# Activation tables loaded by hand, three tiles together behind each norm, and another order in the front of a two-layer trunk

## Chip, cores and metric

The kernel runs on all 8 cores of one Trainium2 chip, one program with different data for each. The time is that of the device, in microseconds, of the slowest core; the profile is of one execution on that core.

## What is computed

Two layers, float32, sequence 1024, width 1024. Layer 0 mixes tokens by sliding-window attention (16 query heads, 2 key heads), layer 1 by a gated linear recurrence; each mixer is followed by a gated FFN with a convolution of three taps. The reference, cut:

```python
c_act = silu(c)
for i in range(2):
    mod = c_act @ ada_w[i] + ada_b[i]
    sh1, sc1, g1, sh2, sc2, g2 = split(mod, 6)
    h = rmsnorm(x, norm1_w[i]) * (1.0 + sc1) + sh1
    y = sliding_window_attention(h, ...) if i == 0 else hgrn2(h, ...)
    x = x + g1 * y
    h = rmsnorm(x, norm2_w[i]) * (1.0 + sc2) + sh2
    x = x + g2 * conv_ffn(h, ffn_w_in[i], ffn_conv_w[i], ffn_conv_b[i], ffn_w_out[i])
return rmsnorm(x, final_norm_w)
```

The recurrence uses `f = lb + (1 - lb) * sigmoid(fl)`, `log f`, a running sum G of it, `exp` of differences of G, `silu` of q and of the gate, and an rmsnorm over each head of its output.

## The kernel before

**Data.** Each core computes 128 rows of the sequence, and halo rows before them: 320 columns in the first norm, 256 in the attention output and first FFN, 130 or 128 at the end. Activations lie transposed: partitions are 128 of the 1024 features, so x is 8 tiles k of [128, columns]. All engines run their own queue, written out by hand and tied by semaphores.

**Weights.** They are 190 tiles of [128, 8, 128] (512 KB), in the order of their use: T_K, T_V, T_Q.., T_AO.. (attention output), T_FFN0.., T_F.. (recurrence, the forget gate f), T_RV, T_RQ, T_G, T_RO.. (recurrence output), T_FFN1... SyncE loads them in this order (`stream_sync`). Up to T_RQ each tile is split in a high and a low part (ScalarE `hi_to` L378, VectorE or, for every fourth, GpSimd `split_lo` L383), four tiles ahead, and a product of one tile is 24 matmuls: 8 k times hi*hi, hi*lo, lo*hi (`product`, L414). From T_RQ on a product is plain float32 (`product_full`, L423), which the trace shows as 16 entries.

**Modulation.** The matrix ada_w comes in units of 1 MB through a ring of four buffers. The first eight units (chunks 0 and 1, shift and scale of the first norm) are used in the front: for each block b of two k, TensorE multiplies unit 2b and 2b+1 (`block_pe`, L565), VectorE copies the rows (`block_copy`, L574), TensorE sums them to columns (`block_sum`, L579), VectorE adds bias and makes the gain (`block_finish`, L588, L593). Later chunks are summed on VectorE (`sum_unit`, L496 and L498) between the steps of the FFNs and of the recurrence output (`sum_at`).

**Front.** SyncE issues vec, x in two halves, identity, units 0 and 1, positions, the valid mask, weight tiles 0 to 2, then units 2 to 7, each from unit 4 on behind the use of its slot. ScalarE loads tables (an automatic load ahead of each function that the current set lacks), applies silu to c, exp to the lower bound, a logarithm of one element to preload its table (`load_log_table`, L321), and squares x; TensorE totals the squares (L662). VectorE waits for the positions, makes the angles of the rotation (L866 to L874), then the key bias (L884), then for each block copies both units' rows, finishes both and applies the norm to two k (`dve_apply`: scaled L710; ScalarE adds the shift to make in_hi L680, VectorE in_lo L692). TensorE runs, per block: unit 2b, the products of block b-1 with the first three weight tiles (`front_products`, L927), unit 2b+1, both sums.

**Norms.** Each norm is: ScalarE squares 8 tiles, TensorE totals them, ScalarE `Ln` (L668), `Exp` with scale -0.5 (L670), VectorE and ScalarE make the 8 input tiles k in turn. TensorE starts the first weight tile's product with a wait for each k, and the other tiles behind it. At the recurrence's output the wait is for groups of three heads (`rec_out_ready`, L1768).

**FFN.** For each of 22 f: two up products into banks (2f, 2f+1) mod 4, taps of the convolution on ScalarE (L1333) and VectorE (L1375, L1377), silu (L1347), product (L1396), and two steps later the down product (L1289, L1294) into eight sums.

**Recurrence.** Eight f products with a sigmoid each (L1606), logarithms (L1576, L1577), v products (L432), q products and gate products (L423) beside levels of decay (exp L1585, L1586; matmuls L1510; collected by VectorE L1683), then silu of q and gate (L1625, L1629), the head norm (L1633, L1636, L1641) and the output y (L1766, L1768).

## Time and profile before

| | us |
|---|---|
| median of 3 runs | 672.94 |
| lowest, highest | 654.41, 697.45 |
| the profiled execution: its time | 656.69 |
| its span on the slowest core (from 645.6 to 655.1 over the cores) | 655.1 |
| TensorE matmul busy | 584.6 (89%) |
| VectorE busy | 432.2 (66%) |
| ScalarE busy | 291.4 (44%) |
| GpSimd busy | 77.7 (12%) |
| moved by DMA | 153.40 MB, mean 234 GB/s |

Times within the profile count from the first instruction of the slowest core. PE is TensorE, PEld its weight loads, DVE VectorE, ACT ScalarE, POOL GpSimd, SPq the SyncE queue that issues transfers. PEclk is the clock granted to TensorE as a share of 2.4 GHz; 0.50 is 1.2 GHz. The span falls in: front to about 58 us, attention to 120, its output to 148, first FFN to 360, recurrence to 490, its output to 514, second FFN to 640, final norm and stores.

### The profile page before, as it was taken

The page shows a single profiled execution, that of the slowest core. Times are in us where ns is not written, and L with a number is a line of the kernel's source. Part 1 is how long each engine was busy: PE and PEld are TensorE (multiplying, and loading weights), DVE is VectorE, ACT ScalarE, POOL GpSimd, SP SyncE. Part 2 cuts the span into 40 slices and gives each one's busy share as a digit, 9 for nine tenths or more (in the row PEclk, how much of TensorE's full clock was granted, in tenths as well). Part 3 has the DMA queues.
Part 4 walks back from the last instruction along what each step waited for, and adds up shares of the span by engine and source line. Part 5 has one row for each costly group of instructions (what it writes and reads, how often), then busy time and mean ns, then how long its engine had stood idle before and what let it go on. Part 6 is the DMA issues. An engine that isn't in the chain of part 4 may idle for free.

```text
span 655.1 us, 12088 instructions; the slowest of 8 cores (645.6 to 655.1 us)
## 1 busy us (share of the span) xinstructions
PE 584.6 (89%) x4930; PEld 554.8 (85%) x4930; DVE 432.2 (66%) x783; ACT 291.4 (44%) x553; POOL 77.7 (12%) x47
## 2 busy tenths in 40 slices
PE   3488898997999999999999799779979799999992
PEld 2267675886999999999998799779979799999992
DVE  0757886337998998989975657838956544633332
ACT  5514665525655445454566779612441232212222
POOL 1001331111112123213131022000000000000000
PEclk9698899996999999999999699979978799999997
DMA  8989876595798888895464152596945989998801
GB/s 243 339 253 318 266 251 194 175 319 182 211 306 282 270 282 230 265 304 192 162 201 161 55 170 99 165 319 207 351 180 186 336 271 328 336 318 297 304 5 37
DMA packets 36398, 153.40 MB, mean 234 GB/s; under 512 B 3952, under 2 KB 5488, under 8 KB 30192
## 3 DMA queue, kind: packets, MB, share of 16 engines
q1 hardware_dynamic: 36336, 152.57, 71.4%
q8 instruction: 40, 0.66, 0.4%
q14 instruction: 22, 0.18, 0.1%
HBM read 152.03 MB, written 0.52 MB: 233 GB/s over the span
## 4 chain that ended last, share of the span: by engine, by line
PE 59%; DVE 22%; ACT 7%; DMA 5%; issue 5%; SPq 0%; POOL 0%; DVEq 0%; ACTq 0%
PE ps L414 19%; PE ps L423 16%; PE ps L1294 6%; PE ps L1289 6%; DVE ada_acc L498 5%; DVE w_hi_lo L383 3%; DMA v_windows<-in_pos_win 2%; DMA w_raw<-in_w 2%; PE ps L927 2%; ACT w_hi_lo L378 2%; PE ps L662 2%; PE ps L512 2%; PE ps L527 1%; DVE AT L1683 1%; PE ps L432 1%
## 5 line engine op out<-in xcount | busy, mean ns | idle before, releaser
L414 PE MATMUL ps<-in_hi_lo,w_hi_lo 128*128 128x256 f32 x1416 | 185.6, 292 | 8.5 <-DVE in_hi_lo L692 4.3
L414 PEld LDWEIGHTS ps<-in_hi_lo,w_hi_lo 128*128 128x128 f32 x1416 | 179.4, 198 | 12.9 <-issue 10.1
L383 DVE TENSOR_TENSOR w_hi_lo<-w_raw,w_hi_lo 128x1024 fp32r<-128x1024 f32 x75 | 98.7, 1330 | 21.5 <-ACT w_hi_lo L378 21.4
L378 ACT ACTIVATE w_hi_lo<-w_raw 128x1024 fp32r<-128x1024 f32 x100 | 102.9, 1050 | 5.2 <-DMA w_raw<-in_w 4.8
L423 PE MATMUL ps<-in_full,w_late 128*128 128x130 f32 x832 | 100.8, 280 | 3.2 <-DVE in_full L688 3.2
L383 POOL TENSOR_TENSOR w_hi_lo<-w_raw,w_hi_lo 128x1024 fp32r<-128x1024 f32 x25 | 67.5, 2699 | 288.4 <-ACT w_hi_lo L378 288.4
L423 PEld LDWEIGHTS ps<-in_full,w_late 128*128 128x128 f32 x832 | 98.2, 194 | 3.5 <-issue 3.3
L1333 ACT ACTIVATE ua<-ps,vec 128x254 f32<-128x254 f32 (+1 forms) x44 | 22.6, 513 | 143.2 <-PE ps L423 63.9
L1294 PE MATMUL ps<-g_hi_lo,w_hi_lo 128*128 128x254 f32 x528 | 65.4, 280 | 2.2 <-DVE g_hi_lo L1365 2.2
L1294 PEld LDWEIGHTS ps<-g_hi_lo,w_hi_lo 128*128 128x128 f32 x528 | 63.4, 189 | 2.8 <-issue 2.7
L498 DVE SCALAR_TENSOR_TENSOR ada_acc<-ada_raw,cond_silu,ada_acc 128x1024 f32<-128x1024 f32 x28 | 52.4, 1870 | 0.6
L1375 DVE SCALAR_TENSOR_TENSOR ua<-ps,vec,ua 128x254 f32<-128x254 f32 (+1 forms) x44 | 18.2, 415 | 44.9 <-ACT ua L1333 44.7
L1289 PE MATMUL ps<-g_full,w_late 128*128 128x128 f32 x352 | 42.5, 275 | 0.0
L1289 PEld LDWEIGHTS ps<-g_full,w_late 128*128 128x128 f32 x352 | 40.8, 192 | 0.0
L1333 ACT ACTIVATE ub<-ps,vec 128x254 f32<-128x254 f32 (+1 forms) x44 | 22.4, 509 | 35.3 <-PE ps L423 29.9
L657 ACT ACTIVATE squares<-x 128x256 f32<-128x256 f32 (+3 forms) x40 | 14.7, 385 | 45.0 <-DVE x L1228 35.9
L1375 DVE SCALAR_TENSOR_TENSOR ub<-ps,vec,ub 128x254 f32<-128x254 f32 (+1 forms) x44 | 18.3, 416 | 22.3 <-ACT ub L1333 19.4
L662 PE MATMUL ps<-squares,ones 128*128 128x256 f32 (+3 forms) x80 | 20.9, 392 | 10.8 <-ACT squares L657 10.6
L498 DVE SCALAR_TENSOR_TENSOR ada_late_acc<-ada_late_raw,cond_silu,ada_late_acc 128x1024 f32<-128x1024 f32 x21 | 26.9, 1282 | 2.9 <-issue 2.2
L662 PEld LDWEIGHTS ps<-squares,ones 128*128 128x128 f32 x80 | 13.6, 205 | 16.0 <-issue 13.4
L432 PE MATMUL ps<-w_hi_lo,in_hi_lo 128*128 128x256 f32 x192 | 23.5, 284 | 2.1 <-DVE w_hi_lo L383 2.1
L432 PEld LDWEIGHTS ps<-w_hi_lo,in_hi_lo 128*128 128x128 f32 x192 | 23.2, 192 | 2.3 <-DVE w_hi_lo L383 2.3
(201 smaller groups left out, 730.1 us busy)
## 6 DMA issues: line engine op xcount, KB each, us to landing
w_raw<-in_w SPq DMA_DIRECT2D x108, 512.0 KB, 5.8
w_late<-in_w SPq DMA_DIRECT2D x82, 512.0 KB, 8.6
ada_raw<-in_ada SPq DMA_DIRECT2D x36, 1024.0 KB, 8.4
ada_late_raw<-in_ada SPq DMA_DIRECT2D x12, 1024.0 KB, 7.6
x<-in_x_win SPq DMA_DIRECT2D x2, 640.0 KB, 7.3
out<-x SPq DMA_DIRECT2D x2, 256.0 KB, 2.4
vec<-in_vec SPq DMA_DIRECT2D x1, 257.5 KB, 3.6
v_windows<-in_pos_win SPq DMA_DIRECT2D x1, 160.0 KB, 13.8
```

What stands on the lines that cost most here:

```text
L378: act.activation(w_hi[n % W_RING], self.raw(n), ACT.Copy).then_inc(self.hi_ready, 1)
L383: eng.tensor_tensor(w_lo[n % W_RING], self.raw(n), w_hi[n % W_RING].bitcast(F32), ALU.subtract).then_inc(ready, 1)
L414: ins = pe.matmul(ps, a[s][:, k], b[:, k, cut], start=(k == 0 and j == 0), stop=(k == KT - 1 and j == 2))
L423: ins = pe.matmul(ps, w[:, k], inputs[:, k], start=(k == 0), stop=(k == KT - 1))
L432: ins = pe.matmul(ps[:, i], a[:, k, t:t + P], w_hl[:, s:s + 2, half, k], start=(i == 0 and k == 0 and j == 0), stop=(k == KT - 1 and j == ...
L498: ins = dve.scalar_tensor_tensor(acc, w, cond[:, k:k + 1], acc, ALU.mult, ALU.add)
L657: act.activation(squares[k % 3][:, 0:self.w], x[:, k, self.cut], ACT.Square).then_inc(self.sq_ready, 1)
L662: pe.matmul(self.ps, ones[:], squares[k % 3][:, 0:self.w], start=(k == 0), stop=(k == KT - 1))\
L1289: ins = pe.matmul(self.acc(d), ws.raw(n)[:, d], g_full[:, g], start=opens, stop=ends, skip_group_check=True)
L1294: ins = pe.matmul(self.acc(d), w[s][:, d], h[:, g, 0:self.w], start=(opens and j == 0), stop=(ends and j == 2), skip_group_check=True)
L1333: act.activation((ua, ub)[side][f % 2][:, 0:w], src, ACT.Identity, bias=self.col(conv_b, side, f), scale=self.col(conv_w + 2 * 2 * FT, sid ...
L1375: st.link(dve.scalar_tensor_tensor(dst, src[:, 1:1 + w], self.col(conv_w + 2 * FT, side, f), dst, ALU.mult, ALU.add))
```

## The change

In the recurrence the loads stand: SIGMOID before the eight sigmoids, LOG before the logarithms, LOG_EXP before the exponentials, SILU_SIN and back around each of the two silus, so that 15 loads are written against 24 in the trace before. Behind the norms of both FFNs and of the recurrence the first three tiles' products run together, k outermost; at the recurrence's output the first two, with the banks reordered. In the front the positions are issued first, the valid mask last, the key bias is made behind the front, and both TensorE's and VectorE's lists go unit by unit, with the front products cut in three. The diff, cut to its core (loads in the recurrence are as told above):

```diff
+SILU_SIN, LOG_EXP, LOG, SIGMOID = 18, 6, 5, 2
...
-        def load_log_table(act, i):
-            act.activation(log_ahead[:, i:i + 1], ones[:, 0:1], ACT.Ln)
+        def use_tables(act, which):
+            act.add_instruction(mybir.InstLoadActFuncSet(name=nc.get_next_instruction_name(), act_func_set_id=which))
...
+        def product_together(pe, ws, outs, n, lo, w, ready):
+            cut = slice(lo, lo + w)
+            for i in range(len(outs)):
+                ws.wait(pe, n + i)
+            for k in range(KT):
+                pe.wait_ge(ready, k + 1)
+                for i, ps in enumerate(outs):
+                    s = (n + i) % W_RING
+                    for j, (a, b) in enumerate(((w_hi, in_hi), (w_hi, in_lo), (w_lo, in_hi))):
+                        ins = pe.matmul(ps, a[s][:, k], b[:, k, cut], start=(k == 0 and j == 0),
+                                        stop=(k == KT - 1 and j == 2), skip_group_check=True)
+                    if k == KT - 1:
+                        ins.then_inc(ws.done, 1)
+        def product_full_together(pe, ws, outs, n, inputs, ready):
+            for i in range(len(outs)):
+                ws.wait(pe, n + i)
+            for k in range(KT):
+                ready(k)
+                for i, ps in enumerate(outs):
+                    ins = pe.matmul(ps, ws.raw(n + i)[:, k], inputs[:, k], start=(k == 0), stop=(k == KT - 1),
+                                    skip_group_check=True)
+                    if k == KT - 1:
+                        ins.then_inc(ws.done, 1)
...
@@ Setup.scalar
+                use_tables(act, SILU_SIN)
                 act.activation(cond_wide[:], c.unsqueeze(2).to_broadcast([P, KT, ROW_COPIES]), ACT.Silu)\
                     .then_inc(s_cond, 1)
                 act.activation(cond[:], c, ACT.Silu).then_inc(s_cond, 1)
+                use_tables(act, LOG_EXP)
@@ start_sync
                     setup.sync(sp)
+                    sp.dma_start(pos_i[:], pos_src).then_inc(s_pos, 16)
...
                     ada.load(sp, 1)
-                    sp.dma_start(pos_i[:], pos_src).then_inc(s_pos, 16)
-                    sp.dma_start(valid[:], valid_src).then_inc(s_valid, 16)
...
                     for u in range(2, FIRST_UNITS):
                         ada.load(sp, u)
+                    sp.dma_start(valid[:], valid_src).then_inc(s_valid, 16)
@@ start_act
-                load_log_table(act, 0)
+                else:
+                    use_tables(act, LOG_EXP)
...
                 n_attn.act_rstd(act)
+                use_tables(act, SILU_SIN)
...
                 ws.hi_to(act, AHEAD - 1)
+                use_tables(act, LOG_EXP)
@@ start_dve (the four key-bias operations move from here to the end, behind the sine's sign)
                     if first:
-                        ada.block_copy(dve, 2 * b)
-                        ada.block_copy(dve, 2 * b + 1)
-                        ada.block_finish(dve, 2 * b)
-                        ada.block_finish(dve, 2 * b + 1)
+                        for u in (2 * b, 2 * b + 1):
+                            ada.block_copy(dve, u)
+                            ada.block_finish(dve, u)
@@ start_pe
                         ada.block_pe(pe, 2 * b)
                     if b > 0:
-                        front_products(pe, b - 1)
+                        front_products(pe, b - 1, T_K, T_V)
+                    if first:
+                        ada.block_sum(pe, 2 * b)
+                    if b > 0:
+                        front_products(pe, b - 1, T_V, T_Q)
                     if first:
                         ada.block_pe(pe, 2 * b + 1)
-                        ada.block_sum(pe, 2 * b)
+                    if b > 0:
+                        front_products(pe, b - 1, T_Q, FRONT_TILES)
+                    if first:
                         ada.block_sum(pe, 2 * b + 1)
@@ OutProjection
-                    return bank(n % 4)[:, 0:self.w]
+                    return bank(n % 4 if self.inputs is None else (0, 3, 1, 2)[n % 4])[:, 0:self.w]
...
+                            if n == 0:
+                                product_full_together(pe, ws, [self.ps(0), self.ps(1)], self.base, self.inputs,
+                                                      lambda k: self.ready(pe, k))
+                            elif n >= 2:
+                                product_full(pe, self.ps(n), ws.raw(self.base + n), self.inputs).then_inc(ws.done, 1)
...
-                    load_log_table(act, 1 + (self.base == T_RO))
@@ Ffn.pe
+                    outs = [self.up_ps(i // 2, i % 2)[:, 0:self.span] for i in range(3)]
+                    if self.full:
+                        product_full_together(pe, ws, outs, self.tile("a", 0), in_full,
+                                              lambda k: pe.wait_ge(self.norm.in_ready, k + 1))
+                    else:
+                        product_together(pe, ws, outs, self.tile("a", 0), self.lo - REACH, self.span, self.norm.in_ready)
...
-                        up(f, 0)
-                        up(f, 1)
+                        if f >= 2:
+                            up(f, 0)
+                        if f >= 1:
+                            up(f, 1)
@@ Ffn.act
+                    use_tables(act, SILU_SIN)
                     for f in range(FT):
...
-                    load_log_table(act, 3 + self.layer)
+                    use_tables(act, LOG_EXP)
@@ rec_pe
-                for h in range(H):
+                product_together(pe, ws, [bank(h)[:, 0:LOCAL] for h in range(3)], T_F, HALO, LOCAL, n_rec.in_ready)
+                for h in range(3, H):
                     f_job(h)
```

## Rows read from the trace of the kernel before

**Rows 1.** The page's 40 slices: busy tenths of TensorE, then GB/s

```profile
PE   3488898997999999999999799779979799999992
...
GB/s 243 339 253 318 266 251 194 175 319 182 211 306 282 270 282 230 265 304 192 162 201 161 55 170 99 165 319 207 351 180 186 336 271 328 336 318 297 304 5 37
```

**Rows 2.** The page's chain that ended last, shares by engine

```profile
PE 59%; DVE 22%; ACT 7%; DMA 5%; issue 5%; SPq 0%; POOL 0%; DVEq 0%; ACTq 0%
```

**Rows 3.** Chain of waits in order of time: start us, us, what

```profile
3.98 13.80 DMA v_windows<-in_pos_win
...
54.66 1.35 PE ps L927 x6
...
151.75 7.53 PE ps L414 x24
```

**Rows 4.** Timeline of the front: start us, us, engine, line, operation, count

```profile
16.92 1.93 PE L565 MATMUL ps<-ada_raw,cond_silu_wide 128*32 128x256 f32 x32
...
24.69 0.63 DVE L884 TENSOR_SCALAR key_bias<-valid 128x128 f32<-128x128 f32 x4
...
28.00 1.01 DVE L710 SCALAR_TENSOR_TENSOR scaled<-x,gain,rstd 128x320 f32<-128x320 f32 x2
...
38.60 1.01 DVE L710 SCALAR_TENSOR_TENSOR scaled<-x,gain,rstd 128x320 f32<-128x320 f32 x2
...
45.74 1.01 DVE L710 SCALAR_TENSOR_TENSOR scaled<-x,gain,rstd 128x320 f32<-128x320 f32 x2
```

**Rows 5.** The DMA issue of 7.4 to 8 us: KB, us to landing

```profile
ada_raw<-in_ada SPq DMA_DIRECT2D x1, 1024.0 KB, 18.5
```

**Rows 6.** Timeline where the front meets the attention stage

```profile
55.52 2.37 POOL L383 TENSOR_TENSOR w_hi_lo<-w_raw,w_hi_lo 128x1024 fp32r<-128x1024 f32 x1 [52.84 <-ACT w_hi_lo L378]
56.04 0.44 ACT L1062 ACTIVATE k_raw<-ps 128x320 f32<-128x320 f32 x1 [0.60 <-PE ps L927]
56.61 1.63 DVE L1087 TENSOR_TENSOR k_swap<-k_raw,rope_sin 128x320 f32<-128x320 f32 x1 [1.24 <-ACT k_raw L1062]
```

**Rows 7.** Lines of ScalarE: xcount, busy us, mean ns, idle before

```profile
L670 ACT ACT_TABLE_LOAD x5 | 6.4, 1283 | 0.1
```

**Rows 8.** Timeline of the norm ahead of the first FFN

```profile
147.62 0.48 ACT L668 ACTIVATE rstd<-ps,eps_col 128x256 f32<-128x256 f32 x1 [0.79 <-PE ps L662]
148.11 1.28 ACT L670 ACT_TABLE_LOAD   x1
149.41 0.42 ACT L670 ACTIVATE rstd<-rstd 128x256 f32<-128x256 f32 x1
...
159.31 0.57 ACT L1333 ACTIVATE ua<-ps,vec 128x254 f32<-128x254 f32 x1 [0.87 <-PE ps L414]
```

**Rows 9.** Windows: us, busy of PE, PEld, DVE, ACT, POOL, PEclk, DMA, GB/s

```profile
151.00:158.00 7.00, 6.25 (x20) 4.71 (x21) 6.76 (x21) 3.88 (x8) 0.00 (x0) 0.51 0.45 166
...
160.00:200.00 40.00, 39.27 (x324) 39.02 (x324) 38.61 (x45) 21.56 (x32) 10.91 (x4) 0.98 0.82 254
```

**Rows 10.** Timeline of the start of the recurrence

```profile
363.82 28.12 PE L414 MATMUL ps<-in_hi_lo,w_hi_lo 128*128 128x256 f32 x192 [4.34 <-DVE in_hi_lo L692]
...
377.58 0.39 ACT L1606 ACTIVATE f<-ps 128x256 f32<-128x256 f32 x1 [1.55 <-PE ps L414]
...
392.38 1.28 ACT L1576 ACT_TABLE_LOAD   x1
```

**Rows 11.** Timeline of the recurrence's output

```profile
488.30 1.28 ACT L1641 ACT_TABLE_LOAD   x1
...
495.21 0.35 DVE L1228 SCALAR_TENSOR_TENSOR x<-ps,mod,x 128x130 f32<-128x130 f32 x1 [1.70 <-PE ps L423]
```

**Rows 12.** Timeline, then a window, of the second FFN

```profile
517.18 13.00 PE L423 MATMUL ps<-in_full,w_late 128*128 128x130 f32 x86 [3.18 <-DVE in_full L688]
...
526.16 0.44 ACT L1333 ACTIVATE ua<-ps,vec 128x128 f32<-128x128 f32 x1
...
530.00:640.00 110.00, 110.00 (x986) 110.00 (x985) 44.36 (x113) 23.94 (x64) 0.00 (x0) 1.00 0.78 263
```

36 lines of the change are left out of this document (19 added, 17 removed).

## The prediction

> **What bounds the kernel now.** I read the page's slices first, to see which engine is full where: TensorE is at 9 to 10 tenths nearly everywhere, with holes in the first seven slices and at the joints between stages [rows 1]. Next the chain of work that ended last: 59% of it is TensorE, 22% VectorE, only 7% ScalarE [rows 2]. So a saving counts only where TensorE stands still; in the second FFN it is busy 110.00 of 110 us [rows 12], and work that reaches this stage earlier moves its end one for one. The last view is the timeline at each hole. There are two kinds. **The front:** the chain holds one transfer of 13.80 us, the positions, from 3.98 on, and the first stage's last products start at 54.66 [rows 3]. **The norms:** TensorE waits while ScalarE does logarithm, table load and exponential, then while the normalised tiles come one k at a time.
>
> **Front.** Before, VectorE can't copy the first modulation rows until the angles are done, though TensorE had finished both units at 18.85 (16.92 + 1.93); the first scaled tile comes at 28.00, after the key bias at 24.69 [rows 4]. With the positions issued ahead of x, they land first and the angle work (7 us on VectorE) lies under the squares. The price is 160 KB ahead of x, some 0.7 us at the 243 GB/s of the first slice [rows 1] (my estimate), less than the removed log preload (1.28 + 0.20 us) that stood before the squares. One table load between logarithm and exponential goes too, so rstd no longer comes after them. TensorE's totals then end near 16.2; unit 0, its copy and sum, unit 1, its copy and sum, one behind the other (the new order waits for the copy of unit 0 first), make about 4.3 us: scaled tile at 20.6, 7.4 us early. This isn't kept whole. The next unit (2), issued at 7.5, takes 18.5 us to land, until 26.0 [rows 5], and TensorE's queue holds its product ahead of the first weight products. With the valid mask (160 KB) moved out of its way I take 25.5. From there: unit 2 1.9 us at the low clock, first weight tile 1.4, sum 0.8, second tile 0.9, unit 3 1.0, third tile 0.9, sum 0.6, modulation and gain 0.4: second scaled pair at 33.4 against 38.60 [rows 4], 5.2 us early. Each later unit pair costs 7.1 us before (38.60 to 45.74). The reordered list holds the same products; only the wait for a copy (0.1 us) goes. Unit 7's slot is free 5 us earlier, so its landing stays ahead of its use. **Front: -5.2**, bounds -7.4 (no landing binds) and -3 (units land 2 us late).
>
> Paid back right behind: the LOG_EXP load now stands ahead of the copy of k, which is queued behind it, 1.28 us from 55.4 where the copy started at 56.04; and the four key-bias operations (0.63 us) fall beside GpSimd's split of 2.37 us, where a VectorE operation of 0.49 us took 1.63 [rows 6]. Since that one ended only when GpSimd had, most of the delay overlaps it: **+0.5**, bounds 0 and +1.3. The load that this replaces, at 62.9, was idle time. The valid mask is issued behind unit 7, lands near 41, and is first read near 50.
>
> **Table loads.** Five stand between logarithm and exponential of the norms [rows 7], one more in the head norm at 488.30. The front's is counted; the other five are on the path, 1.283 us each. The hand-loaded ones number 15 instead of 24, and all but the one above lie where ScalarE waits anyway (for matmuls of the FFN, for the copies of q). For the cost of a removed load I take the row: Ln ends 148.10, the load starts 148.11 and Exp 149.41 [rows 8]. The Trainium skill, "ScalarE: Activation LUTs", section "What ACT_TABLE_LOAD costs", has 1283 ns for the load, as here, plus a drain of about 1380 ns. The trace has no room for that drain between the rows, so it isn't in the sum; it is a rival below.
>
> **Three tiles together.** Before, the first FFN's first product takes 7.53 us for 24 matmuls [rows 3] because in_lo comes every 0.98 us, and the next two follow (ScalarE reads the first at 159.31 [rows 8]): third tile done near 166. Afterwards nine matmuls run per k, 1.08 us at 0.12 each at full clock, so 72 take 8.64. The clock decides. It was at half (1.2 GHz) from the start of this product to about 161.5 (mean 0.51 from 151 to 158, 0.98 over 160 to 200 [rows 9]); TensorE had stopped just before the Ln at 147.62, and had run back to back from 158.2 on before it rose. Without the load the gap is 2.9 us instead of 4.2, so whether the clock falls is open. If it falls, I add 2 us to the three tiles (4 us at half speed).
> - First FFN: the three are done at 159.2 or 161.2, 5 to 7 us early, but this gain is lost: VectorE is busy 38.61 of the next 40 us [rows 9] (modulation sums, weight splits) and holds TensorE at the down product of 192.6. What counts is when the *first* tile ends, 159.28 before. Together (and 1.28 early) it ends at 158.4 or, at the low clock, 160.4: **+0.1**, bounds -0.9 and +1.1, its load included.
> - Recurrence: before, product start 363.82, third tile 377.55 [rows 10], then TensorE-bound jobs of 2.88. After, start 362.54, end 371.2 or 373.1: -6.3 or -4.4. ScalarE's splits (2.6 us a head) keep up. **-5.3**; it carries on to the load of the log table at 392.38, unchanged.
> - Recurrence output, two tiles: the exponential is 1.28 early, but the first tile shares TensorE with the second. It ended at 495.1 and releases the modulation sums [rows 11] that bound this stage; 16 more matmul passes ahead of its end cost 0 to 1.9 us: **-0.4**, bounds -1.3 and +0.6.
> - Second FFN: before, start 517.18, third tile 525.92; after, start 515.9, 48 passes of 0.112 = 5.4: end 521.3, or 523.3 at the low clock. The stage is TensorE-bound [rows 12]: **-3.6**, bounds -4.6 and -2.6.
> - Final norm: one load, **-1.3**.
>
> **Sum.** -5.2 +0.5 +0.1 -5.3 -0.4 -3.6 -1.3 = -15.2 us. Against the profiled execution's own 656.7 this gives **641.5 us**. The median of the three runs shown, 672.9, is 16 us above; the lowest, 654.4, is near the profiled one, and the forecast is for executions like that.
>
> **Rivals.**
> - *The clock stays up at the joints* (0.18): gaps of 2.1 to 3.0 us where 3.3 to 4.2 fell. For: every gap gets shorter than the 3.2 to 4.2 us that stand before the slow products. Against: the gap before 517.18 was only 3.18 us [rows 12], and it had fallen. All upper bounds: -0.9 -6.3 -1.3 -4.6 -1.3 -4.7 = -19.1: 637.6 us.
> - *The front gives nothing* (0.18): the front is bound by transfers, the units being 8.4 MB of some 11.8 MB; if units 5 to 7 land as late as before relative to their use, or the attention stage waits for weights, its 4.7 us go: 646 us.
> - *A removed load frees a drain too* (0.03): a mechanism hidden inside the 0.48 us Ln rows. A drain as long as the load would double the five: 635 us. The page named above says so; the rows leave 0.02 us.
> - *Slower, by the low clock* (0.06): if the three-tile products ran wholly at 1.2 GHz, 72 matmuls take 17.3 us. The first FFN's first tile ends at 166.4, +7.1; the third in the recurrence +2.3; second FFN +0.8; recurrence output +0.6; with the front -4.7 and the last load -1.3: +4.8, 661 us. It is slower than before from about 10 us at low clock per product on. Against it: full activity brought the clock back after 3 to 4 us each time.
> - My own sum (0.55): 637 to 648 from its bounds.
>
> **How the numbers follow.** The range 633 to 652 takes in the first three rivals, and above them the low-clock bounds together with a lost front (656.7 - 6.6 = 650). Faster by over 2%, about what a measurement of this kernel can tell from no change, means under 643.6: about six in ten of my own case, nearly all of the first rival and the third, little of the second: 0.56. Slower by over 2% needs more than the last rival gives: 0.03. Same: 0.41.
>
> **What would show it.** Right: first scaled pair near 20.6, second near 33.4, the last front products near 49.5; no load behind any Ln; tile 3 of the recurrence near 4 to 6 us early against its stage's start; VectorE still full behind the first FFN's start. Wrong: unit 2 landing much later than 25.5; first FFN taking several us less between its norm and its end, which would mean VectorE wasn't the limit; or half clock through more than 5 us of three-tile products.

## The result, and the profile after

Four executions of each kernel ran in turn on one chip: 647.09 us median (643.95 to 648.32) against 665.49 (654.41 to 697.45). Executions in which the cores of one die ran at a lowered clock are left out of every ratio, and of the medians and slowest cores below; only their undisturbed cores count, in the mean core. The ratio of the rest is 0.9866, interval 0.9828 to 0.9904, so 1.3% faster. The forecast was 641.5 us, which is 0.977 of the 656.7 it was summed against. The direction held, the size did not: some 9 us came where 15.2 were forecast, and 641.5 lies below all four times (the range of 633 to 652 holds them).

The page after: its first line, the slices of TensorE, of its clock and of the transfers, the chain that ended last, and one new line of the costliest groups.

```profile
span 644.3 us, 12079 instructions; the slowest of 8 cores (631.8 to 644.3 us)
...
PE   2787887998699999999999899879989799999993
...
PEclk9699999998799999999999899879979799999997
...
GB/s 247 339 319 300 311 196 183 214 329 146 207 294 278 295 255 249 253 305 201 150 203 193 31 225 103 147 300 243 336 203 180 353 289 327 340 328 294 301 22 37
...
PE 62%; DVE 19%; ACT 7%; DMA 6%; issue 4%; SPq 1%; POOL 0%; DVEq 0%; ACTq 0%
...
L689 PE MATMUL ps<-squares,ones 128*128 128x256 f32 (+3 forms) x80 | 20.5, 385 | 13.7 <-DMA ident<-in_ident 12.1
```

Against [rows 1] and [rows 2] the second slice of TensorE is fuller (2 7 8 7 where 3 4 8 8 stood) and VectorE's share of the chain is 19% for 22%. The last line is new: TensorE's first sum of squares now waits for the identity until 12.1. And the cores lie further apart: 631.8 to 644.3, where before it was 645.6 to 655.1. The view of all cores, after:

```profile
core 0: 642.4 us, clock 0.962
core 1: 637.8 us, clock 0.956
core 2: 631.8 us, clock 0.969
core 3: 641.7 us, clock 0.960
core 4: 644.3 us, clock 0.957
core 5: 632.8 us, clock 0.967
core 6: 642.7 us, clock 0.957
core 7: 639.6 us, clock 0.959
```

Since the time is that of the slowest core, two figures are kept apart from here on. *Mean core* is the mean span over the cores of all executions of a kernel (24 cores in e5, 26 in e7, 28 or more in the others; the two comparisons of the changed kernel differ by 1.2 us, so I trust it to about 1 us). *Slowest* is the slowest core's span, averaged over the executions. Before: 648.5 and 652.9 over the comparisons below. Changed: 637.7 and 644.4 over its two. The mean core gained 10.8 us, the slowest 8.5.

The same stages by marks that both traces have (ScalarE's instructions, mean over the eight cores of the profiled execution, in us). The changed kernel was profiled twice; the last column is the run without any together-product, below.

| stretch | before | changed | changed, again | none together |
|---|---|---|---|---|
| start to Ln ahead of the first FFN | 148.7 | 144.5 | 144.8 | 144.7 |
| to Ln ahead of the recurrence | 212.0 | 212.8 | 213.0 | 211.4 |
| to the exponential of the q decays | 56.1 | 50.7 | 50.8 | 54.2 |
| to SiLU of q | 27.4 | 29.3 | 28.4 | 26.7 |
| to the squares of the head norm | 36.0 | 35.1 | 35.3 | 35.2 |
| to Ln ahead of the second FFN | 29.5 | 29.1 | 27.6 | 27.2 |
| to its third tap | 15.5 | 13.5 | 13.3 | 13.7 |
| to the last Ln | 113.2 | 113.2 | 113.2 | 113.2 |
| to ScalarE's last instruction | 2.0 | 0.7 | 0.7 | 0.7 |

The front on TensorE and VectorE after (timeline, core 4), which answers to [rows 4]:

```profile
12.13 6.17 PE L689 MATMUL ps<-squares,ones 128*128 128x320 f32 x16 [12.13 <-DMA ident<-in_ident]
...
26.51 1.94 PE L592 MATMUL ps<-ada_raw,cond_silu_wide 128*32 128x256 f32 x16 [3.48 <-DMA ada_raw<-in_ada]
```

```profile
23.45 1.01 DVE L737 SCALAR_TENSOR_TENSOR scaled<-x,gain,rstd 128x320 f32<-128x320 f32 x2
...
35.39 1.01 DVE L737 SCALAR_TENSOR_TENSOR scaled<-x,gain,rstd 128x320 f32<-128x320 f32 x2
```

The first scaled pair comes at 23.45 instead of 28.00, the second at 35.39 instead of 38.60. Those rows of before are of core 1; in the mean over the eight cores the pairs come at 23.3 instead of 27.5, at 35.4 instead of 38.9, and the fourth at 49.3 instead of 53.7. Modulation unit 2 is the next limit: TensorE waits 3.48 us for it. The joint behind the front answers to [rows 6]:

```profile
51.82 2.85 DVE L927 TENSOR_SCALAR key_bias<-valid 128x128 f32<-128x128 f32 x4
51.87 1.28 ACT L321 ACT_TABLE_LOAD   x1
51.93 2.38 POOL L383 TENSOR_TENSOR w_hi_lo<-w_raw,w_hi_lo 128x1024 fp32r<-128x1024 f32 x1 [49.24 <-ACT w_hi_lo L378]
53.16 0.44 ACT L1099 ACTIVATE k_raw<-ps 128x320 f32<-128x320 f32 x1
```

The norm ahead of the first FFN, which answers to [rows 8]: Exp stands right behind Ln. Then two windows of it, one of the recurrence's start and one of the second FFN's, all of core 4 (columns as in [rows 9]): on this core the granted clock falls to its lower level behind each of these norms.

```profile
144.38 0.47 ACT L695 ACTIVATE rstd<-ps,eps_col 128x256 f32<-128x256 f32 x1 [0.79 <-PE ps L689]
144.89 0.42 ACT L697 ACTIVATE rstd<-rstd 128x256 f32<-128x256 f32 x1
...
156.89 0.56 ACT L1379 ACTIVATE ua<-ps,vec 128x254 f32<-128x254 f32 x1 [1.56 <-PE ps L428]
```

```profile
148.00:152.00 4.00, 4.00 (x23) 4.00 (x22) 3.86 (x14) 2.06 (x5) 0.00 (x0) 0.57 0.51 206
152.00:200.00 48.00, 42.94 (x343) 42.59 (x342) 42.62 (x56) 25.07 (x37) 11.15 (x4) 0.93 0.75 222
360.00:364.00 4.00, 3.48 (x18) 3.52 (x19) 3.85 (x10) 3.59 (x10) 0.00 (x0) 0.57 0.00 0
...
507.00:514.00 7.00, 5.96 (x28) 6.00 (x29) 4.32 (x16) 1.19 (x1) 0.00 (x0) 0.52 1.03 387
```

It does not fall on every core. The three tiles of the recurrence together (timeline), and the window around their start, on core 0 and then the timeline on core 4:

```profile
361.91 8.87 PE L428 MATMUL ps<-in_hi_lo,w_hi_lo 128*128 128x256 f32 x72 [3.05 <-DVE in_hi_lo L719]
...
360.00:364.00 4.00, 2.09 (x17) 2.12 (x18) 3.45 (x9) 3.14 (x9) 0.00 (x0) 1.00 0.00 0
```

```profile
360.51 10.21 PE L428 MATMUL ps<-in_hi_lo,w_hi_lo 128*128 128x256 f32 x72 [3.05 <-DVE in_hi_lo L719]
```

TensorE stood still for 3.05 us on both. The clock stayed at its upper level there on cores 0, 1, 2, 3 and 6 of this profile (72 matmuls in 8.87 us) and fell on the other three (10.2 to 10.4 us).

The chain of waits of core 4 in the recurrence shows where its gain is handed back:

```profile
413.84 12.07 DMA w_raw<-in_w
425.91 0.04 issue
425.95 3.84 PE ps L450 x16
```

The q weights' fifth tile, 512 KB, is on the chain for 12.07 us. It is issued behind two late modulation units of 1 MB each.

### The profile page after: what moved, and what is told of

It reads as the page before. It is cut to its first block, busy times and chain, and to the rows that moved or that the text cites. A ratio compares the mean times of both kernels' runs of the same rounds, so it can differ in the third digit from the quotient of the medians.

```text
span 644.3 us, 12079 instructions; the slowest of 8 cores (631.8 to 644.3 us)
## 1 busy us (share of the span) xinstructions
PE 575.4 (89%) x4930; PEld 548.7 (85%) x4930; DVE 434.5 (67%) x783; ACT 277.6 (43%) x538; POOL 78.4 (12%) x47
## 4 chain that ended last, share of the span: by engine, by line
PE 62%; DVE 19%; ACT 7%; DMA 6%; issue 4%; SPq 1%; POOL 0%; DVEq 0%; ACTq 0%
PE ps L414 17%; PE ps L450 14%; PE ps L1331 7%; PE ps L1326 6%; DVE ada_acc L525 4%; PE ps L428 3%; DMA ada_raw<-in_ada 3%; DVE w_hi_lo L383 3%; DMA w_raw<-in_w 2%; PE ps L440 2%; ACT w_hi_lo L378 2%; PE ps L964 2%; PE ps L689 2%; PE ps L539 2%; ACT probs L1081 1%
## 5 line engine op out<-in xcount | busy, mean ns | idle before, releaser
L414 PE MATMUL ps<-in_hi_lo,w_hi_lo 128*128 128x256 f32 x1272 | 158.2, 284 | 1.0 <-POOL w_hi_lo L383 0.5
L414 PEld LDWEIGHTS ps<-in_hi_lo,w_hi_lo 128*128 128x128 f32 x1272 | 154.4, 192 | 2.5 <-issue 1.5
L450 PE MATMUL ps<-in_full,w_late 128*128 128x130 f32 x784 | 92.2, 275 | 0.0
L450 PEld LDWEIGHTS ps<-in_full,w_late 128*128 128x128 f32 x784 | 89.9, 190 | 0.0
L1331 PE MATMUL ps<-g_hi_lo,w_hi_lo 128*128 128x254 f32 x528 | 67.3, 285 | 6.1 <-DVE g_hi_lo L1412 6.1
L1331 PEld LDWEIGHTS ps<-g_hi_lo,w_hi_lo 128*128 128x128 f32 x528 | 65.3, 195 | 6.6 <-issue 6.6
L1422 DVE SCALAR_TENSOR_TENSOR ua<-ps,vec,ua 128x254 f32<-128x254 f32 (+1 forms) x44 | 18.2, 414 | 49.3 <-ACT ua L1379 49.1
L525 DVE SCALAR_TENSOR_TENSOR ada_acc<-ada_raw,cond_silu,ada_acc 128x1024 f32<-128x1024 f32 x28 | 48.3, 1725 | 0.6
L684 ACT ACTIVATE squares<-x 128x256 f32<-128x256 f32 (+3 forms) x40 | 14.7, 384 | 50.8 <-DVE x L1267 38.4
L1379 ACT ACTIVATE ub<-ps,vec 128x254 f32<-128x254 f32 (+1 forms) x44 | 22.3, 506 | 29.3 <-PE ps L450 27.0
L689 PE MATMUL ps<-squares,ones 128*128 128x256 f32 (+3 forms) x80 | 20.5, 385 | 13.7 <-DMA ident<-in_ident 12.1
L525 DVE SCALAR_TENSOR_TENSOR ada_late_acc<-ada_late_raw,cond_silu,ada_late_acc 128x1024 f32<-128x1024 f32 x21 | 26.9, 1283 | 4.2 <-issue 3.4
L689 PEld LDWEIGHTS ps<-squares,ones 128*128 128x128 f32 x80 | 13.3, 202 | 18.8 <-issue 14.9
L459 PE MATMUL ps<-w_hi_lo,in_hi_lo 128*128 128x256 f32 x192 | 25.0, 294 | 2.1 <-DVE w_hi_lo L383 2.1
L459 PEld LDWEIGHTS ps<-w_hi_lo,in_hi_lo 128*128 128x128 f32 x192 | 24.7, 203 | 2.3 <-DVE w_hi_lo L383 2.3
```

Of the source, the lines that this page charges most:

```text
L414: ins = pe.matmul(ps, a[s][:, k], b[:, k, cut], start=(k == 0 and j == 0), stop=(k == KT - 1 and j == 2))
L450: ins = pe.matmul(ps, w[:, k], inputs[:, k], start=(k == 0), stop=(k == KT - 1))
L459: ins = pe.matmul(ps[:, i], a[:, k, t:t + P], w_hl[:, s:s + 2, half, k], start=(i == 0 and k == 0 and j == 0), stop=(k == KT - 1 and j == ...
L525: ins = dve.scalar_tensor_tensor(acc, w, cond[:, k:k + 1], acc, ALU.mult, ALU.add)
L689: pe.matmul(self.ps, ones[:], squares[k % 3][:, 0:self.w], start=(k == 0), stop=(k == KT - 1))\
L1331: ins = pe.matmul(self.acc(d), w[s][:, d], h[:, g, 0:self.w], start=(opens and j == 0), stop=(ends and j == 2), skip_group_check=True)
```

## The experiments

Times are medians, ratios are to the kernel before on the same chip, run in turn.

| kernel | us | ratio, 95% | mean core | slowest |
|---|---|---|---|---|
| changed (first comparison) | 647.1 | 0.9866, 0.9828 to 0.9904 | 638.3 | 644.6 |
| e1 changed, again | 645.9 | 0.9885, 0.9826 to 0.9944 | 637.1 | 644.1 |
| e2 recurrence singly | 645.7 | 0.9877, 0.9840 to 0.9913 | 639.1 | 643.8 |
| e5 small late units | | | 635.3 | |
| e6 both | 645.2 | 0.9828, 0.9781 to 0.9874 | 638.8 | 642.9 |
| e7 units behind | 646.3 | | 639.3 | 644.6 |
| e8 identity early | 643.4 | | 636.7 | 641.5 |
| e9 identity, key bias | 643.9 | 0.9825, 0.9780 to 0.9871 | 636.2 | 642.5 |
| e10 both FFNs singly | 644.2 | 0.9846, 0.9801 to 0.9890 | 636.4 | 642.0 |
| e11 loads put back | 651.6 | 0.9965, 0.9943 to 0.9986 | 645.0 | 650.1 |
| e12 old order | 645.4 | 0.9838, 0.9772 to 0.9904 | 636.8 | 642.7 |
| e13 positions late | 653.1 | 0.9971, 0.9935 to 1.0007 | 645.1 | 651.1 |
| e14 none together | 646.4 | 0.9858, 0.9808 to 0.9907 | 637.6 | 644.2 |
| e15 best | 642.6 | 0.9786, 0.9719 to 0.9852 | 635.1 | 640.7 |
| e16 best, units moved | 644.2 | 0.9806, 0.9749 to 0.9863 | 636.0 | 642.0 |
| e17 before, positions first | 650.1 | 0.9927, 0.9889 to 0.9964 | 644.5 | 648.2 |
| e18 positions and loads | 642.6 | 0.9822, 0.9783 to 0.9862 | 636.8 | 640.6 |
| e19 best, old order | 642.6 | 0.9819, 0.9770 to 0.9867 | 635.7 | 640.6 |
| e20 e18 and identity, bias | 644.0 | 0.9834, 0.9807 to 0.9862 | 636.3 | 642.0 |

For e5, e7 and e8 there are too few executions for an interval (one, two and two), so they are judged by marks and cores.

### The recurrence: does its gain reach the end?

e1 is the changed kernel again, beside the others. In e2 the three decay tiles run singly:

```diff
-                product_together(pe, ws, [bank(h)[:, 0:LOCAL] for h in range(3)], T_F, HALO, LOCAL, n_rec.in_ready)
-                for h in range(3, H):
+                for h in range(H):
                     f_job(h)
```

> The changed kernel as it is, beside the three others. All theories: the first sum of squares of the recurrence's output norm comes near 485 us, the exponential that opens the q decays near 408, the SiLU of q near 439.5, so about 4 us of the 8.5 us that the recurrence had gained by its exponentials are gone again by the SiLU of q; about 0.987 of the kernel before.

> One part undone: the recurrence's first three decay tiles one after another again, the table loads and all else as changed. Theory A (the 4.8 us that three tiles together bring are gone again before the SiLU of q, because the q weights' fifth tile comes at the pace of the transfers and not at TensorE's): sigmoids and logarithms 4 to 5 us later, but the SiLU of q within 1 us of the changed kernel and the time within 1.5 us of it (0.985 to 0.990 of before). Theory B (they are worth what they bring, and the loss sits in the added table loads and VectorE's chain of decays): the SiLU of q and the end 4 to 5 us later, ratio 0.993 to 0.996.

Measured: in e2 the stretch from Ln to the q decays takes 3.7 us more (54.5 against 50.8), and the next one, to SiLU of q, 2.0 less (26.5 against 28.4). The mean core loses 2.0 us against e1 (1.4 against both runs of the changed kernel), the slowest nothing (643.8 against 644.1). Theory A holds for the time, and about half of it for the mean core.

What the three tiles together bring at the start is in part the clock. Counted from the first product on, the kernel before ran at half clock for 9.0 to 9.4 us on all eight cores, and with single tiles (e2, e14, e18) it is 6.8 to 7.9 us in the mean. With three together it is 0 us on five cores and 3.0 to 3.4 us on the other three in the first profile, and in e1 it is four cores to four. The first 72 matmuls take 8.9 or 10.2 to 10.4 us, against 12.4 to 13.8 in e14.

e5 and e6 take most of the transfer away: the two late units bring 64 KB each, and VectorE sums a stretch of x of the same size in their place, so both kernels compute the second layer's last modulation chunk from wrong data (diff of e5 without that line; e6 has the edit of e2 too):

```diff
-                sp.dma_start(raw[:].rearrange("p k n -> p (k n)"), ada_in[u]).then_inc(landed, 16)
+                if u in (LATE_UNIT, LATE_UNIT + 1):
+                    sp.dma_start(raw[:, 0, 0:128], ada_in[u][:, 0:128]).then_inc(landed, 16)
+                else:
+                    sp.dma_start(raw[:].rearrange("p k n -> p (k n)"), ada_in[u]).then_inc(landed, 16)
```

> The two modulation units that are loaded ahead of the q weights' fifth tile bring 64 KB each instead of 1 MB, and VectorE sums a stretch of x in their place, in as many elements (so the late modulation of the second layer's last chunk is wrong in its first half); all else as changed. Theory A (q weights at the pace of the transfers): TensorE's wait for the fifth q weight tile goes on every core, the clock stays at its upper level there, the SiLU of q comes 3 to 5 us earlier than the changed kernel's 437.7 to 439.6, and the end 3 to 5 us earlier, ratio to before 0.979 to 0.983. Theory B (VectorE's chain and the table loads hold it): SiLU of q within 1 us, ratio 0.986 to 0.990.

> The small units, and the recurrence's first three decay tiles one after another again (data left out as in the run beside it). Theory A: with the transfers out of the way TensorE's order is the limit, so the single tiles now cost their full 4 to 5 us against the run with three together and small units, at the SiLU of q and at the end; ratio 0.985 to 0.990. Theory B: 4 to 5 us above the changed kernel, ratio 0.993 to 0.996; that has been made unlikely by the run with single tiles and full units, which ended level with the changed kernel.

Measured: the stretch to SiLU of q takes 25.0 us on every core of both, where the changed kernel has 25.0 to 32.8. TensorE's rows of core 4, first changed, then e5 (timeline):

```profile
419.25 1.96 PE L450 MATMUL ps<-in_full,w_raw 128*128 128x130 f32 x16
425.95 3.84 PE L450 MATMUL ps<-in_full,w_raw 128*128 128x130 f32 x16 [4.74 <-DMA w_raw<-in_w]
```

```profile
420.23 3.75 PE L450 MATMUL ps<-in_full,w_raw 128*128 128x130 f32 x32
423.81 1.95 PE L1571 MATMUL ps<-v_natural,f 128*128 128x128 f32 x16
```

The wait of 4.74 us goes, and so does the half clock behind it (3.84 us for 16 passes that take 1.96). The mean core of e5 is 2.4 us below that of the changed kernel (635.3 against 637.7). Without the wait the single tiles cost 3.5 us on the mean core (638.8 against 635.3), where with it they cost 1.4 to 2.0: theory A's mechanism is shown. Its size at the end (4 to 5 us) was too high.

e7 leaves nothing out and loads the two units behind all q tiles:

```diff
-ADA_AT += [T_RQ + 4, T_RQ + 6, BEFORE_RO, BEFORE_RO, ...]
+ADA_AT += [T_RQ + 7, T_RQ + 7, BEFORE_RO, BEFORE_RO, ...]
-        fixed = [T_RQ + RAW_RING] * 2 + [T_G + 4] * 2 + ...
+        fixed = [T_RQ + REC_HEADS] * 2 + [T_G + 4] * 2 + ...
```

> Nothing left out: the two late modulation units are loaded behind all eight q weight tiles instead of behind four, and VectorE sums both after its last copy of q. Theory A: the SiLU of q 4 us earlier or more (two units' sums also leave VectorE's way to it), the gate tiles behind it 0 to 2 us nearer to the limit, the end 3 to 5 us earlier than the changed kernel, ratio 0.978 to 0.983. Theory B: the sums hold VectorE's first operand instead, no gain, ratio 0.986 to 0.989. A third case: the two units' 2 MB only meet the gate tiles in place of the q tiles, and the gain at the SiLU of q is gone by the squares of the output norm.

Measured, core 5 (timeline):

```profile
428.36 3.75 PE L450 MATMUL ps<-in_full,w_raw 128*128 128x130 f32 x32
435.44 4.79 PE L450 MATMUL ps<-in_full,w_late 128*128 128x130 f32 x26 [3.34 <-DMA w_late<-in_w]
```

The q stretch is 23.6 us on all cores, the next one (to SiLU of the gates) 29.5 to 35.0 instead of 25.9. Together 55.7 against 54.3 in e1: the third case, the units meet the gate tiles instead. e16 tries it once more on top of the best version, with units 38 and 39 behind all gate tiles too (`[T_RO] * 2` for `[T_G + 4] * 2`):

> The same, and the order of the transfers in the recurrence changed: units 36 and 37 behind the q tiles (their sums behind the last copy of q), units 38 and 39 behind all gate tiles instead of between them, where their issue waits for those sums. Theory K (the gate tiles were late in the run with units behind because the issue of the next two units held up theirs): q stretch 23.6 on all cores, SiLU of q to SiLU of the gates back at 25.9 to 28 us against 29.5 to 35, mean core 2 to 4 us and slowest 3 to 6 us below its neighbour, ratio 0.972 to 0.978. Rival (the volume of q tiles, two units and gate tiles bounds the stretch, whatever the order): both stretches together 54 to 57 us as in the changed kernel, ratio as its neighbour's.

It comes to 55.5 us for both stretches and 642.0 on the slowest core against e15's 640.7: no gain, the rival is right. Neither of the two other orders is better; only with less to move (e5) does the wait go.

**Which core waits.** The wait is not spread evenly. Two windows of e1, cores 6 and 7:

```profile
411.00:421.00 10.00, 9.90 (x87) 9.52 (x85) 6.12 (x11) 7.49 (x11) 0.00 (x0) 1.00 0.66 218
...
411.00:421.00 10.00, 8.44 (x76) 8.25 (x76) 4.66 (x9) 6.24 (x9) 0.00 (x0) 1.00 0.90 328
```

Core 7 (second row) moves 328 GB/s and never waits for a q tile (stretch 25.0 us); core 6 moves 218 and waits later on (30.0). Each core's window counts from its own first instruction, so they needn't be the same 10 us; core 7 had reached the stretch 1.7 us earlier, by its own count. For one and the same work the difference stays: from the issue of the first of the two late units to the landing of the fifth q tile it is 8.7 us on core 7 and 12.3 on core 6. I compared the neighbours 0-1, 2-3, 4-5 and 6-7 in the sixteen profiles that still have the wait: in 55 of 64 pairs the two differ by over 2 us here, and in 50 of those 55 the core that comes later waits longer. The shorter stretch of a pair is 25.6 us in the mean, the longer 30.2. The Trainium skill, "HBM Reference", section "Specifications (TRN2)", says that the two NeuronCores of one domain share its bandwidth; the pairing in the traces agrees with that, though no run here takes one core of a pair away. Between cores, this one stretch carries 68% of the spread before (slope of the stretch against the total over the cores) and 56% in six profiles of the changed kernel and its near variants, and in all sixteen profiles the slowest core had come second of its pair.

That looks like the place where 2.3 of the mean core's 10.8 us stay, but e6 speaks against it. There the stretch is 25.0 us on every core, and the spans still lie between 632.1 and 642.8 us; the neighbours 0-1 and 2-3 differ by 9.7 and 9.3, over the other stretches. The slowest core is 4.1 us above the mean core in e6, 4.7 in e2, which has the wait, 4.4 before, and 6.7 in the changed kernel. So without this wait the cores spread elsewhere, and why the changed kernel's slowest core gained less stays open.

### The FFNs

e10 puts both FFNs back to single tiles (the call of the together-products goes, `up(f, 0)` and `up(f, 1)` run for every f, the wait for each k moves into the first).

> The three tiles together behind the norms of both FFNs undone (one after another, as before), all else as changed. Theory E (the first FFN is VectorE-bound behind its start, so that only the first tile's end counts there): its first tap comes 0.5 to 1 us earlier, the tenth one 0.5 to 1.5 us earlier than in the changed kernel. Theory F (the second FFN is TensorE's): the stretch from its logarithm to its third tap 1.5 to 2.5 us longer (15.5 against 13.3 in the changed kernel and 15.5 before, all with low clock in it). Sum: +1 us on the mean core, the time 0 to 1.5 us above the changed kernel, ratio 0.986 to 0.990. Rival of E: the first FFN keeps the 5 us of its three tiles, then the sum is +4 to +7 us and the ratio 0.993 or more.

Measured: first FFN, Ln to first tap 10.9 us against 12.4, and its whole stretch 211.6 against 213.0. So theory E: together costs 1.4 us there. Second FFN, Ln to third tap 13.9 against 13.3 and 13.5: together is worth 0.4 to 0.7, where I took 2.3 beside the load. TensorE's timeline of core 4 from the first input on, first e10, then the changed kernel:

```profile
499.59 13.15 PE L450 MATMUL ps<-in_full,w_late 128*128 128x130 f32 x96 [1.89 <-DVE in_full L715]
```

```profile
508.04 8.37 PE L440 MATMUL ps<-in_full,w_late 128*128 128x130 f32 x48 [1.89 <-DVE in_full L715]
516.24 5.53 PE L450 MATMUL ps<-in_full,w_late 128*128 128x130 f32 x48
```

On this core 96 passes end 13.15 us after the start singly, and 13.73 us together (516.24 + 5.53 - 508.04). It is not typical: over the eight cores the means are 13.8 us singly (13.6 in e14), 13.4 and 13.2 together, so together is 0.2 to 0.7 faster. A window of e10 says why it isn't more:

```profile
498.00:502.00 4.00, 2.41 (x10) 2.36 (x10) 3.44 (x13) 1.70 (x3) 0.00 (x0) 0.50 1.04 280
```

From its start at 499.59 TensorE is busy for all 2.41 us up to 502.00, 0.24 us a pass at half clock. A single tile at that clock leaves no hole between its inputs for a second and third tile to fill. Nor do the tiles together shorten the half clock here, as they do at the recurrence: it lasts 4.5 and 5.1 us in the mean of the two profiles, 4.1 in e14 and 5.2 in e10.

### Loads, positions, order

e11 puts two loads back at each norm:

```diff
                 r = rstd[:, 0:self.w]
+                use_tables(act, LOG)
                 act.wait_ge(self.totalled, KT)
                 act.activation(r, self.ps, ACT.Ln, ...)
+                use_tables(act, LOG_EXP)
                 act.wait_ge(self.log_ready, 1)
                 act.activation(r, r, ACT.Exp, scale=-0.5)
```

> Two table loads put back by hand at each of the five norms: the logarithm's set ahead of the wait for the sum of squares, the set with both between the logarithm and the exponential; nothing left out. Theory G (a load costs its own 1.28 us on the path and no more): from logarithm to exponential 1.8 us instead of 0.5, so +1.3 us at each norm on whose exponential the next stage waits, at all five +5 to +6.5 us on the mean core and the time; a part of it may be hidden at the first norm, where the first units' sums come about as late. Theory H (a load also drains the pipeline between the two dependent operations, about as long again): +2.5 us each, +10 to +13 us. Ratio to before 0.994 to 0.998 by G, 1.002 to 1.007 by H.

Measured +7.3 us on the mean core. The rows at the first FFN's norm (timeline, core 0):

```profile
145.05 1.28 ACT L321 ACT_TABLE_LOAD   x1
146.34 0.47 ACT L696 ACTIVATE rstd<-ps,eps_col 128x256 f32<-128x256 f32 x1
146.84 1.28 ACT L321 ACT_TABLE_LOAD   x1
148.13 0.42 ACT L699 ACTIVATE rstd<-rstd 128x256 f32<-128x256 f32 x1
```

Ln to Exp is 1.79 us against 0.51: the load costs its 1.28 us and no more. Five make 6.4; the rest is the load ahead of Ln, which here starts too late to be done when the sum is ready. Theory G holds, if for a little over its 6.5 us, and H falls. The Trainium skill ("ScalarE: Activation LUTs", "What ACT_TABLE_LOAD costs") has the 1283 ns, which agrees, and a drain of about 1380 ns more. By my estimate from the page's figure five of those would have added 6.9 us, and neither rows nor sum have room for them.

e13 issues the positions where they were, e17 moves only them in the kernel before (diff of e17):

```diff
                     setup.sync(sp)
+                    sp.dma_start(pos_i[:], pos_src).then_inc(s_pos, 16)
                     half = KT // 2 * WIN
 ...
                     ada.load(sp, 1)
-                    sp.dma_start(pos_i[:], pos_src).then_inc(s_pos, 16)
```

> Only the positions issued where they were, behind x, the identity and the first two modulation units; all else as changed. Theory J (the front's gain is the positions'): the angles end near 24 as before, the first scaled tile comes 3.5 to 5 us later than in the changed kernel (in_hi near 27.5 to 28.5 against 23.6), the logarithm ahead of the first FFN 3 to 5 us later, the time 3 to 4.5 us longer, ratio to before 0.990 to 0.995. The identity then lands 0.5 us earlier, so the first logarithm comes near 17.8. Rival (the removed loads and the missing log preload make it): under 1.5 us, ratio under 0.989.

> One part alone: the kernel before, with only the positions' issue moved ahead of x; its table loads, order, key bias and products stay. Theory J: the angles end near 11, the first scaled tile comes near 22.5 (28.0 before), the logarithm ahead of the first FFN 4 to 6 us earlier than 148.9, and the mean core 4.5 to 6.5 us below before's 648.2; ratio 0.989 to 0.994. If it were worth the 7.8 us that undoing it cost, the mean core would come near 640.5 and the ratio below 0.989; the difference is then the new order, which with late positions hands each unit over singly.

Measured: undoing it costs 7.4 us on the mean core, doing it alone gains 4.0 (644.5 against 648.5), with the first FFN's Ln at 144.5 in the mean against 148.7. VectorE of e13 and of e17 (timeline, core 4):

```profile
17.52 0.33 DVE L898 CAST k_swap<-v_windows 128x320 f32<-128x320 int32 x1 [13.58 <-DMA v_windows<-in_pos_win]
...
29.72 1.01 DVE L737 SCALAR_TENSOR_TENSOR scaled<-x,gain,rstd 128x320 f32<-128x320 f32 x2
```

```profile
3.88 0.33 DVE L866 CAST k_swap<-v_windows 128x320 f32<-128x320 int32 x1
...
22.50 1.01 DVE L710 SCALAR_TENSOR_TENSOR scaled<-x,gain,rstd 128x320 f32<-128x320 f32 x2
```

The gain of the front is the positions'. The other 3.4 us of e13 fit the new order: with late positions its first pair is scaled at 29.7 in the mean over the cores, where the kernel before had 27.5, and units are handed over singly. No run has late positions with the old order and the new loads, so this is not shown. e12 puts only the old order back (one block of `front_products` behind unit 2b; both copies, then both finishes):

> Only the order of the front undone: on TensorE both units of a pair and then both sums behind all products of the pair before, on VectorE both copies and then both finishes. The table loads, the early positions and the late key bias stay. Theory I (the order is worth most of the front's 5.5 us between the first logarithm and that of the first FFN): that stretch 3 to 4.5 us longer (129.5 to 131 against 126.3), the time 2 to 4 us above the changed kernel, ratio 0.991 to 0.995. Rival: the modulation units come at the pace of the transfers and the order is nearly free, 0 to 1 us; the front's gain then is that of the loads and of the positions.

Measured: the stretch from the first Ln to that of the first FFN 126.0 us against 126.0 and 126.4 in the changed kernel, the time within the interval. The order is worth nothing where the positions are early; the rival held.

e8 and e9 look at the identity and the key bias (e9 has both edits):

```diff
                     setup.sync(sp)
+                    setup.sync_ident(sp)
                     sp.dma_start(pos_i[:], pos_src).then_inc(s_pos, 16)
 ...
                         for u in (2 * b, 2 * b + 1):
+                            if u == FIRST_UNITS - 1:
+                                ...  # wait for valid, the four key-bias operations
                             ada.block_copy(dve, u)
```

> The identity (64 KB) is issued ahead of the positions and of x instead of behind them; all else as changed. Theory C (TensorE's first sum of the norm waits for the identity, 12.1 in the changed kernel against squares ready from 9.1): the sum starts at 9.5 to 10.6, the logarithm of the first norm 1.5 to 2 us earlier (16.5 to 17), the front and the end 1 to 2 us earlier, ratio 0.984 to 0.987. Rival: x comes 0.2 to 0.4 us later, the squares set the sum's pace and the modulation units that of the front behind it, so the logarithm comes earlier but the last front product within 0.5 us, and the time is the changed kernel's.

> Nothing left out: the identity issued ahead of the positions, and VectorE's four key-bias operations put between its fourth pair's two modulation units instead of behind the front. Theory C: the first logarithm at 16.5 to 17.5 (18.4 in the changed kernel). Theory D (one of the four key-bias operations is held 2.4 us by GpSimd's 2.37 us weight split, and k_swap starts 1 us late behind it): without it k_swap starts 1 us earlier, the logarithm ahead of the first FFN 1 us earlier over the front; both together 2 to 2.5 us on the mean core and 1.5 to 2.5 us on the slowest, ratio to before 0.982 to 0.986. Rival: GpSimd's split meets k_swap itself (as it did in the kernel before, 1.80 us there where 0.48 is its pace alone) and nothing comes of D: ratio 0.985 to 0.988.

Measured, e9's TensorE (timeline, core 4):

```profile
10.22 6.05 PE L689 MATMUL ps<-squares,ones 128*128 128x320 f32 x16 [10.22 <-ACT squares L684]
...
25.40 1.93 PE L592 MATMUL ps<-ada_raw,cond_silu_wide 128*32 128x256 f32 x16 [4.72 <-DMA ada_raw<-in_ada]
```

The first Ln is 1.3 us (e8) and 1.9 us (e9) earlier, but TensorE then waits 4.72 us for unit 2 instead of 3.48; the Ln of the first FFN comes 0.2 to 0.8 us earlier and the mean core gains 1.0 to 1.5. Theory C is right for the Ln and mostly spent at the unit. The key bias: theory D falls to its rival for the most part. GpSimd's split of 2.37 us then meets k_swap, which takes 0.92 us and ends at 54.61, where it ended at 55.07: 0.5 us of the 1 expected.

### All of it, and combinations

> All products behind the norms one tile after another again: recurrence, both FFNs, recurrence output; loads and front stay as changed. From the single undos: recurrence +2.0, first FFN -1.5, second FFN +0.7 on the mean core, recurrence output 0 to +1: +1.2 to +2.2 us on the mean core (638.5 to 640), 0 to +1.5 on the slowest, ratio to before 0.985 to 0.990. If the together-products carry each other (an earlier recurrence finds its weights ready), +4 us or more, ratio over 0.992.

> The changed kernel with the old order in the front and every product behind a norm one tile at a time: what is left of the change is the positions first, valid and key bias late, and the hand-written table loads. Theory: these are the whole change, mean core 636 to 638.5, ratio 0.983 to 0.988. Rival: order and together-products help only each other, so that without both it is 3 us or more above the changed kernel, ratio over 0.990.

e14 (no together-product at all) ends level with the changed kernel, 637.6 and 644.2. e18 also has the old order, so it is positions and loads alone: 636.8 and 640.6. The mean core of this chip's kernel before was 648.5. So the positions give 4.0 and the loads 7.3 (e11), in sum 11.3 where the whole change measured 10.8; together-products and order give nothing in all, and on the slowest core rather cost (644.4 against 640.6, though the intervals of the ratios overlap). From e17 to e18, on one chip, it is 7.7 us (644.5 to 636.8) for the loads, with the valid mask and the key bias late. The together-products are nothing only as a sum: 1.4 to 2.0 us gained in the recurrence and 0.4 to 0.7 in the second FFN stand against 1.4 lost in the first FFN and 0.4 to 1.8 at the recurrence's output.

> Nothing left out: identity ahead of the positions, key bias inside the front, the first FFN's tiles one after another (the second's stay together). Sum of the single effects on the mean core: identity and bias -1, first FFN -1.5: near 635 where the changed kernel has 637 to 638; the slowest core near 641, the time 641 to 643, ratio to before 0.980 to 0.983. Rival: what comes earlier is taken back at the q weights on the slower core of each pair, ratio 0.984 to 0.987.

> The best combination so far (identity ahead of the positions, key bias inside the front, the first FFN's tiles singly) with the old order of the front. The first in_hi 1 to 1.5 us earlier than its 21.8 (as the old order alone gave), the mean core within 1 us of 635.1, ratio 0.977 to 0.982; a gain of the order would show at the logarithm ahead of the first FFN, under 142 against 142.7.

> The changed kernel with the old order in the front and every product behind a norm singly, and with the identity ahead of the positions and the key bias inside the front. Expected from its neighbour without the last two (636.8 on the mean core, 642.6 us, ratio 0.9822): first logarithm near 16.8 instead of 18.5, of which 0 to 1.5 us last: mean core 635.5 to 637, 641 to 643 us, ratio 0.978 to 0.983. That is below the changed kernel by 3 to 5 us. Rival: no gain over its neighbour, because the first pair waits for the units and not for the sum of squares: the logarithm ahead of the first FFN stays at 144.

e15 has identity and key bias early and a single first FFN; e19 the old order on top; e20 is e18 with identity and key bias early. All three are 11 to 13 us faster than before and 2 to 4.5 us below the changed kernel; their intervals overlap with each other's and with its. The best ratio is e15's, 0.9786. e20's two edits brought e18 nothing (636.3 against 636.8).

## Why the prediction was right and wrong

- **Front, -5.2 and +0.5: right in cause, near in size.** -4.2 and -3.9 measured up to the first FFN's Ln, -4.7 forecast. The positions are shown to be the cause. Inside, three times missed: the totals ended at 18.30 and not at 16.2, as TensorE waited for the identity, which I had not followed through SyncE's queue; the first scaled pair came at 23.45, not 20.6; and the second at 35.39, not 33.4, since unit 2 landed at 26.5 (25.5 forecast) and the list behind it took 8.9 us, not 7.9. So at the second pair only 3.5 us of the 5.2 were there (mean over the cores), and the later pairs, 7.0 us apart instead of 7.4, brought 0.8 more, which I had not forecast: in part luck. That the reordered lists bring nothing of their own was in the sum; the run confirms it.
- **Loads, 1.28 us each: right.** In e11 the five between Ln and Exp give 6.4, and no drain.
- **First FFN, +0.1 with bounds up to +1.1: right in mechanism.** The three tiles are early and that gain is lost (VectorE busy 42.62 of 48 us), the first tile is late: +0.8 to +1.0 measured, near the upper bound. The single version shows that without it the removed load would have stood as 0.5.
- **Recurrence, -5.3, "it carries on to the load of the log table", unchanged: the first half right to 0.1 us, the step that failed is the second.** The stretch to the q decays fell by 5.3 to 5.4. That it met the middle of my two cases is luck: some cores kept the upper clock and some did not, 8.87 and 10.2 us for the 72 matmuls where I had 8.64 and 10.6. I followed the gain to the logarithms and stopped there. The q tiles behind them come at the pace of the transfers: their stretch is 1.0 to 1.9 us longer, of the three together tiles' 3.5 us the mean core keeps 1.4 to 2.0 and the slowest none. It was there to be read: the trace of the kernel before has waits for w_raw of up to 3.7 us on five of its cores in this stretch.
- **Recurrence output, -0.4:** -0.4 and -1.9 in the two profiles. In bounds or better. With single tiles it is 27.2 us, 2.2 less than before, of which the removed load explains 1.3 (the rest is not explained); the two tiles together cost 0.4 to 1.8.
- **Second FFN, -3.6, bounds -4.6 and -2.6: too high.** -2.0 and -2.3 measured. The mis-sized term is the 48 passes at 0.112 us, 5.4 us or 7.4 with low clock: they took 8.37 on core 4 and 8.1 and 7.8 in the means, the clock of core 4 being at its lower level from 507 to 514. Behind it stands a missed thought: at that clock a single tile has no holes.
- **Final norm, -1.3:** -1.3.
- **Slowest and mean core.** I summed one core and took it for the time. The mean core's gain is 10.8 us, and 2.3 of it don't reach the slowest; no run shows why.
- **Rivals.** The clock staying up, which I held for unlikely (0.18 for all joints), came in part: at the recurrence on five cores of eight in one profile and four in the other, at the first FFN on one of eight in each, at the second FFN on none. The gap did not decide it: 3.05 us at the recurrence on all eight. Where it fell, half clock lasted 2.9 to 6.0 us, longer than my 3 to 4 but not the 10 that would have made it slower. The front gave what it should.

How the miss adds up, in means over the two profiles of the changed kernel: front 0.6 too high, first FFN 0.8, q stretch 1.4, second FFN 1.5, and 1.5 too low in the rest of the recurrence and its output: 2.8 us. With the 2.3 between mean and slowest core that is the 5 us between 641.5 and the medians of 645.9 and 647.1. The other 1.6 between the forecast gain of 15.2 and the 8.5 measured lie in the start: I subtracted from 656.7, where this kernel has 655.1 in the median of the later comparisons.

## What to carry to other kernels

Follow a gain past the stage in which it arises to the next transfer that has a fixed pace: if the rows before already show waits for weights there, on any core, the gain ends there. Work put into a hole behind a norm may run at half clock, where the hole is no longer there; but it can also bring the clock back sooner (0 to 3.5 us at half clock instead of 9 at the recurrence). Look at each wait of the first engine in the queue of a moved transfer, even the 64 KB ones; and of several edits made at once, run each alone, since here one DMA issued earlier and five loads removed were the whole of it.

## What the runs showed of the hardware that was not expected

- Neighbouring cores (0-1, 2-3, 4-5, 6-7) fare differently in a stretch that both spend on transfers: 8.7 and 12.3 us for the same transfers on cores 7 and 6, and in 50 of 55 pairs the later core waited longer. That one takes from the other fits this, but no run separates them.
- A wait of 4.74 us for weights on TensorE was followed by half clock (3.84 us for 16 passes that otherwise take 1.96), one of 0.93 us on core 5 was not (2.06). A gap of 3.05 us at the recurrence was followed by it on three cores and not on the other five.
- Of four key-bias operations on VectorE (2.85 us together) one took 2.4 us beside a GpSimd subtraction of 2.38 us, the others 0.22. Moved away, they left the same subtraction to meet the next VectorE operation, 0.92 us instead of 0.48.
